# Four pooling projections among the last value products, pooling products three pairs behind, one gated pair ahead of another

## The chip, the cores and the metric

The kernel runs on the 8 cores of one Trainium2 chip. Each core computes one of the 8 sequences of the batch by itself, with the same program and without any exchange. The metric is the time on the device in microseconds (us) of the slowest core.

## The reference, cut to what matters

Two layers over x of 2048 positions and 2048 channels; each is x + RMSNorm(Mixer(RMSNorm(x))).

```python
# layer 0
q, k, v, u, g = split(h @ w_in)                  # 1024 each, g 2048
a  = stick_breaking_attention(q, k, v)           # 8 heads of 128
po = multiscale_pool(u, pool_w, pool_scale)      # 4 groups of 256 channels, windows 2, 4, 8, 16
x  = x + rms_norm((concat([a, po]) * silu(g)) @ w_out, ln_post)
# pooling, per group: (mean of the trailing window - token) @ pool_w[group] * pool_scale
# layer 1
hc, bc, cc, ga, gb, g = split(h @ w_in)          # 1024 each, g 2048
c_out = bc * conv3(cc * hc)
d = conv31(ga * sigmoid(gb)) + dconv_b
d = silu(layer_norm(d))
x = x + rms_norm((concat([c_out, d]) * silu(g)) @ w_out, ln_post)
```

## The kernel before, in words

There is one program per engine, each an order written out by hand; the engines meet at semaphores. The sequence is stored reversed and cut into four position groups of 512 columns (`tg` 3 to 0, 3 first). TensorE's results go to eight PSUM banks. A planner (`plan_fills`, line 125) walks through TensorE's order once, and gives each result its bank and the number of its fill and of its emptying in that bank. All programs look their waits up there: `full[b]` counts fills, `drained[b]` emptyings. A product waits until its bank has been emptied of the result before.

**Attention.** 320 steps (8 heads of 40), each up to 512 keys of a block of 128 queries. Step t on TensorE: the scores of step t (`scores`, bank t mod 3), the transposition of a short tile by TensorE (`turn_short`, bank 3), pieces of other projections put between (`UNITS`), and the value products of step t - 8 (`values`, line 552; banks 4 and 5). ScalarE takes a sigmoid (line 785), VectorE scans (line 993), GpSimd subtracts neighbours (line 1293). A full tile of 512 is then transposed by a DMA on SP's queue (line 1485), for which its value products wait. VectorE multiplies finished query groups with the gates (`gated`, line 1006). Behind step 319 come 8 more rounds that hold only what is left of transpositions and value products.

**Pooling.** A pair (group gi, position group tg) is two chunks of 128 channels. There are 16 pairs: for each tg the groups 3 and 0, then for each tg the groups 2 and 1. A chunk is a projection of 16 matmuls (`proj`, line 453) in one of banks 0 to 5. ScalarE moves it to a tile U (line 720). VectorE forms the window sums in gi + 1 additions (`pool_chunk`, line 1038) and the difference (lines 1048, 1052; one of six tiles Pt). A pair's product with `pool_w` (`pool_lin`, line 592) goes to banks 6 and 7, and VectorE scales and gates it out of them (line 1066). Before, TensorE does the product of a pair behind the projections of the next pair, and VectorE evicts it behind the chunks of the next pair. The tail of a U tile is cleared or copied by GpSimd (lines 1336, 1340; `tail_done`), for which ScalarE waits. GpSimd begins with it once all value products are done (`av_done` 320), since U lies where attention's tiles were.

**First output product.** 16 rows of 128 positions, four products of 16 matmuls each (line 632), through the eight banks in turn. ScalarE and VectorE compute the two norms (lines 820 to 832 and 1095 to 1113). GpSimd adds the residual (line 1354) to a row that SP loads, and SP stores the row and transposes the normed row by DMA into the next layer's input (line 1509, `h1_in`).

**Gated chunks of layer 1.** 8 chunks; for each tg a pair of projections (`glu`), the gate's and the value's, in one of three bank pairs in turn, (4,5), (0,1), (2,3). ScalarE takes the sigmoid. VectorE multiplies into one buffer `dt` (line 1086), which SP stores as a whole (line 1541, `dz_out`) and loads back in another layout (line 1547) for the convolution (`conv`, line 652). The multiply of a later chunk waits until the store of the chunk before has landed. Between the multiplies of chunk 0 and of chunk 1 VectorE builds three filters (line 1127). The weights of a chunk are loaded by GpSimd's queue (line 1251) into one of two buffers; the second one lies where the first output weights were.

Of the kernel before, what the change touches and what calls it, by code (L numbers as in the profile page):

```python
# [19 lines left out]
N_STEPS = 8 * STEPS_A_HEAD  # L20
# [24 lines left out]
def attention_steps():  # L45

    steps = []
    for h in range(8):
        for ro, qi in enumerate(x for p in range(8) for x in (p, 15 - p)):
            n = 2048 - 128 * qi  # L50
            for c in range((n + 511) // 512):
                nn = min(512, n - 512 * c)
                steps.append(dict(h=h, q=qi, c=c, n=nn, i0=128 * qi + 512 * c, id=len(steps), first=(c == 0),
                                  last=(512 * c + nn == n), row=ro % 2, chunks=(n + 511) // 512))
    return steps
# [28 lines left out]
    return 2 + ((3 - tg) * 4 + cc) % 6  # L84


STEPS = attention_steps()
UNITS = units_by_step(STEPS)
POOL_ORDER = [(pas, tg, gi) for pas in range(2) for tg in (3, 2, 1, 0) for gi in ((3, 0), (2, 1))[pas]]
POOL_CHUNKS = [(gi, cc, tg) for pas, tg, gi in POOL_ORDER for cc in range(2)]  # L90
CHUNK_AT = {key: m for m, key in enumerate(POOL_CHUNKS)}
GLU_BANKS = ((4, 5), (0, 1), (2, 3))
GS_OF = (0, 1, 2, 0, 1, 2, 0, 1)
ORDER1 = list(range(8, 16)) + list(range(8))
# [31 lines left out]
def plan_fills():  # L126

    f = Fills()
    ring = {"n": 0}

    def turn(lo, hi):
        b = lo + ring["n"] % (hi - lo)
        ring["n"] += 1
        return b

    for q in range(4):
        f.add(("gpre", q), 4 + q)
    for n in range(16):
        f.add(("tr", n, 0), 0)
        f.add(("tr", n, 1), 1)  # L140
        if n == 4:
            for cc in range(4):
                f.add(("g", 0, cc, 3), g0_bank(cc, 3))
        if n >= 8:
            cc, tg = n % 4, 4 - n // 4
            f.add(("g", 0, cc, tg), g0_bank(cc, tg))
    for cc in range(4):
        f.add(("g", 0, cc, 0), g0_bank(cc, 0))
    for u, (tg, cc) in enumerate((t, c) for t in (3, 2) for c in range(4)):
        f.add(("g", 1, cc, tg), (2 + u) % 8)  # L150
    ring["n"] = 2
    for tg in (1, 0):
        for cc in range(4):
            f.add(("g", 1, cc, tg), turn(0, 8))
    for cc in range(4):
        for tg in (3, 2, 1, 0):
            f.add(("g", 2, cc, tg), turn(4, 8))
    pj = {"n": 0}

    def piece(u):  # L160
        if u[0] == "g3" or u[3] == 0:
            f.add(u[:3], 6 + pj["n"] % 2)
            pj["n"] += 1

    for u in head_units(0):
        piece(u)
    for t in range(N_STEPS + LV):
        if t < N_STEPS:
            f.add(("z", t), t % 3)
        for s in turned(t):  # L170
            if s["n"] < 512:
                f.add(("at", s["id"]), 3)
        for u in UNITS[t]:
            piece(u)
        if t >= LV:
            s = STEPS[t - LV]
            if s["first"] and s["q"] in (0, 4, 15, 11):
                f.add(("av", s["h"], s["q"] // 4), 4 if s["q"] < 8 else 5, by_full=False)
    late = None
    for pas, tg, gi in POOL_ORDER:  # L180
        for cc in range(2):
            f.add(("u", gi, cc, tg), turn(0, 6))
        if late:
            for oc in range(2):
                f.add(("pl", *late, oc), 6 + oc)
        late = (gi, tg)
    glu_n = {"n": 0}

    def glu(c, tg):
        b1, b2 = GLU_BANKS[glu_n["n"] % 3]  # L190
        glu_n["n"] += 1
        f.add(("sg", c, tg), b1)
        f.add(("ga", c, tg), b2)

    for n in range(16):
        for dg in range(4):
            f.add(("o0", n, dg), turn(0, 8))
            if n == 0 and dg == 1:
                for oc in range(2):
                    f.add(("pl", *late, oc), 6 + oc)  # L200
    for tg in (3, 2, 1, 0):
        glu(0, tg)
    for c in range(1, 8):
        for k, tg in enumerate((3, 2, 1, 0)):
            glu(c, tg)
            for gg in convs_behind(c, k):
                f.add(("cv", gg), 6 + gg % 2)
    for g in range(4):
        f.add(("cv", 24 + g), 6 + g % 2)
    for c in range(8):  # L210
        for tg in (3, 2, 1, 0):
            if c == 1 and tg == 2:
                f.add(("ln", 0), 6)
                f.add(("ln", 1), 7)
            f.add(("h", c, tg), turn(0, 6))
            if c == 0 and tg < 3:
                for gg in (28,) if tg == 2 else (29,) if tg == 1 else (30, 31):
                    f.add(("cv", gg), 6 + gg % 2)
    for c in range(8):
        for tg in (3, 2, 1, 0):  # L220
            for j in range(4):
                f.add(("s", c, tg, j), turn(0, 8))
    for n in range(16):
        for dg in range(4):
            f.add(("o1", n, dg), turn(0, 8))
    return f


def build():
# [27 lines left out]
    with ExitStack() as st:  # L257
# [189 lines left out]
        def tensor_program():  # L447
# [123 lines left out]
            for t in range(N_STEPS + LV):  # L571
                if t < N_STEPS:
                    scores(STEPS[t])
                for s in turned(t):
                    if s["n"] < 512:
                        turn_short(s)
                for u in UNITS[t]:
                    piece(u)
                if t >= LV:
                    values(STEPS[t - LV])  # L580

# [14 lines left out]
            late = None  # L596
            for pas, tg, gi in POOL_ORDER:
                if tg == 3:
                    T.wait_ge(wu_in[gi], 64 if gi in (3, 0) else 16)
                for cc in range(2):  # L600
                    proj(("u", gi, cc, tg), wu[gi], cc * 128, R0, tg)
                if late:
                    pool_lin(*late)
                late = (gi, tg)


            def glu(c, tg):
# [8 lines left out]
            for n in range(16):  # L616
                i = 15 - n
                if n % 4 == 0:
                    for oc in range(2):
                        b, f, d = FL["pl", 1, 3 - n // 4, oc]  # L620
                        T.wait_ge(drained[b], d)
                for dg in range(4):
                    if n == 0:
                        if dg == 0:
                            T.wait_ge(wo0h_in[0], 16)
                            T.wait_ge(wo0h_in[1], 16)
                        else:
# [7 lines left out]
                    if n == 0 and dg == 1:  # L635
                        pool_lin(*late)
            for tg in (3, 2, 1, 0):
                glu(0, tg)


            def conv(gg):
# [14 lines left out]

            for c in range(1, 8):
                for k, tg in enumerate((3, 2, 1, 0)):
                    glu(c, tg)
# [272 lines left out]
        def vector_program():  # L932
# [134 lines left out]
                                           op1=MUL).then_inc(drained[b], 1)  # L1067

            V.wait_ge(fm_in, 16)
            late = None  # L1070
            for pas, tg, gi in POOL_ORDER:
                for cc in range(2):
                    pool_chunk(CHUNK_AT[gi, cc, tg], gi, cc, tg)
                if late:
                    pool_lin(*late)
                late = (gi, tg)


            def glu(c, tg):
# [10 lines left out]
            for n in range(16):  # L1090
                s4, rs, ss = 32 + 4 * (n % 4), 64 + 2 * (n % 4), 80 + 2 * (n % 4)
                if n == 0:
                    pool_lin(*late)
                V.wait_ge(osq_done, 4 * n + 4)
                V.tensor_reduce(out=stat[:, rs:rs + 1], in_=stat[:, s4:s4 + 4], axis=mybir.AxisListType.X,
                                op=ADD).then_inc(osum_done, 1)
# [152 lines left out]
        def gpsimd_program():  # L1249
# [417 lines left out]
```

## Time and profile before

| | |
|---|---|
| median of 3 runs | 2146.88 us (2143.65 to 2526.62) |
| profiled execution | 2144.68 us, span of its slowest core 2143.6 us |
| spans of the eight cores | 2135.0 to 2143.6 us |
| TensorE busy | 2097.3 us, 98% of the span, 10960 matmuls |
| VectorE busy | 994.2 us, 46% |
| ScalarE busy | 637.2 us, 30% |
| GpSimd busy | 605.9 us, 28% |
| chain that ended last | PE 91%, DMA 4%, each other engine 1% or less |

PE is TensorE's matmuls, PEld its weight loads, DVE is VectorE, ACT ScalarE, POOL GpSimd, SP the engine that issues most DMAs. Lines such as L453 are lines of the kernel. All times are of the slowest core of one profiled execution. In a timeline row, the first number is the start in the span and the second the duration of that many instructions in a row; a matmul's end is modelled, and the next one starts 0.16 us before it. Behind an idle stretch the row says in brackets how long the engine was idle and what released it. The granted clock is a share of TensorE's full clock.

### The profile page before, as it was taken

The numbers are of one execution on the slowest core, as the hardware profiler recorded it, in microseconds if no ns is written. First come the engines' busy times: TensorE is split into PE (matmuls) and PEld (weight loads), VectorE is DVE, ScalarE is ACT, GpSimd is POOL, SyncE is SP. The second block draws the span as 40 slices with busy tenths as digits, with TensorE's granted clock in tenths as the row PEclk, the third lists the DMA queues.
The fourth block names the chain that finished last, engine by engine and source line by source line (L and its number), as shares of the span: only waits on it lengthen the run. The fifth ranks groups of instructions, "written<-read, shape, count | busy, mean of one in ns | idle before, by whom it ended". The sixth has DMA issues, their size and how long they took to land.

```text
span 2143.6 us, 32391 instructions; the slowest of 8 cores (2135.0 to 2143.6 us)
## 1 busy us (share of the span) xinstructions
PE 2097.3 (98%) x10960; PEld 1022.0 (48%) x10960; DVE 994.2 (46%) x1190; ACT 637.2 (30%) x1298; POOL 605.9 (28%) x651
## 2 busy tenths in 40 slices
PE   5999999999999999999999999999999999999998
PEld 3544455555555444444445555544444444444443
DVE  5500177787777678444434433556323332322222
ACT  4511255555454311233322222443000000012221
POOL 0000066666666501233323433400000000003333
PEclk9999999999999999999999999999999999999999
DMA  9441176766667527777764334574422223364444
GB/s 274 122 69 30 16 104 102 101 103 100 96 99 106 80 40 133 152 199 197 196 172 118 93 84 118 105 197 150 79 40 40 40 40 54 67 116 157 150 146 157
DMA packets 228946, 238.14 MB, mean 111 GB/s; under 512 B 177073, under 2 KB 204209, under 8 KB 213041
## 3 DMA queue, kind: packets, MB, share of 16 engines
q1 hardware_dynamic: 205650, 164.25, 29.1%
q0 software_dynamic: 23136, 71.83, 21.4%
q8 instruction: 92, 1.51, 0.3%
q14 instruction: 68, 0.56, 0.1%
HBM read 215.58 MB, written 50.33 MB: 124 GB/s over the span
## 4 chain that ended last, share of the span: by engine, by line
PE 91%; DMA 4%; SPq 1%; POOL 1%; DVE 1%; issue 1%; ACT 1%; POOLq 0%; DVEq 0%; ACTq 0%
PE ps L453 62%; PE ps L632 10%; PE ps L711 10%; DMA ATt<-At 2%; PE ps L565 2%; PE ps L535 2%; PE ps L652 2%; POOL At L1293 1%; SPq L1485 1%; PE ps L592 1%; DMA wg<-w0g 1%; PE ps L465 1%; DMA xq<-x 1%; PE ps L544 0%; DVE Cr L993 0%
## 5 line engine op out<-in xcount | busy, mean ns | idle before, releaser
L453 PE MATMUL ps<-R,w1s 128*128 128x512 bf16 x2048 | 442.2, 379 | 0.0
L453 PE MATMUL ps<-R,wh 128*128 128x512 bf16 x1536 | 378.0, 380 | 0.0
L1293 POOL TENSOR_TENSOR At<-Cr 128x512 bf16<-128x512 f32 (+3 forms) x320 | 288.4, 912 | 272.3 <-DVE Cr L993 227.8
L453 PE MATMUL ps<-R,wg 128*128 128x512 bf16 x1536 | 338.0, 380 | 0.0
L453 PEld LDWEIGHTS ps<-R,w1s 128*128 128x128 bf16 x2048 | 200.4, 98 | 241.6
L453 PEld LDWEIGHTS ps<-R,wg 128*128 128x128 bf16 x1536 | 149.4, 98 | 175.4 <-issue 1.4
L453 PE MATMUL ps<-R,w1c 128*128 128x512 bf16 x1024 | 224.3, 379 | 1.5 <-DMA R<-xn 1.5
L993 DVE TENSOR_TENSOR_SCAN Cr<-ps,Cr,msk 128x512 f32<-128x512 f32 (+2 forms) x192 | 207.9, 1083 | 34.5 <-ACT ps L785 15.4
L453 PEld LDWEIGHTS ps<-R,wh 128*128 128x128 bf16 x1536 | 146.2, 98 | 136.9 <-issue 0.5
L785 ACT ACTIVATE ps<-ps 128x512 f32<-128x512 f32 (+3 forms) x320 | 165.2, 521 | 151.5 <-PE ps L535 150.7
L993 DVE TENSOR_TENSOR_SCAN Cr<-ps,msk 128x512 f32<-128x512 f32 (+3 forms) x128 | 143.1, 1119 | 103.6 <-ACT ps L785 86.2
L632 PE MATMUL ps<-R,R 128*128 128x512 bf16 x768 | 168.5, 379 | 0.0
L453 PEld LDWEIGHTS ps<-R,w1c 128*128 128x128 bf16 x1024 | 98.6, 98 | 119.4 <-issue 2.0
L1442 POOL TENSOR_TENSOR xr<-xr,tmp 128x512 f32<-128x512 f32 x62 | 76.8, 1270 | 175.3 <-DVE tmp L1233 148.0
L1354 POOL TENSOR_TENSOR xr<-xr,tmp 128x512 f32<-128x512 f32 x64 | 79.0, 1267 | 150.3 <-DVE tmp L1106 87.6
L565 PEld LDWEIGHTS ps<-ATt,Vt 128*128 128x128 bf16 x1088 | 85.4, 98 | 70.4 <-issue 6.0
L632 PEld LDWEIGHTS ps<-R,R 128*128 128x128 bf16 x768 | 75.1, 98 | 90.7
L565 PE MATMUL ps<-ATt,Vt 128*128 128x128 bf16 x1088 | 112.0, 219 | 3.1 <-DMA ATt<-At 3.1
L453 PE MATMUL ps<-R,wu 128*128 128x512 bf16 x512 | 114.5, 383 | 0.0
L711 PE MATMUL ps<-wo,Ry 128*128 128x512 bf16 x512 | 113.1, 379 | 0.0
L711 PE MATMUL ps<-R,Ry 128*128 128x512 bf16 x512 | 113.1, 379 | 0.0
L535 PE MATMUL ps<-kT,qT 128*128 128x512 bf16 (+3 forms) x320 | 111.1, 348 | 0.1
(130 smaller groups left out, 1809.6 us busy)
## 6 DMA issues: line engine op xcount, KB each, us to landing
xr<-x SPq DMA_DIRECT2D x16, 1024.0 KB, 7.9
x1s<-xr SPq DMA_DIRECT2D x16, 1024.0 KB, 4.7
w1s<-w1s POOLq DMA_DIRECT2D x8, 2048.0 KB, 15.3
xr<-x1s SPq DMA_DIRECT2D x16, 1024.0 KB, 6.7
out<-xr SPq DMA_DIRECT2D x15, 1024.0 KB, 4.7
wh<-w0h POOLq DMA_DIRECT2D x32, 384.0 KB, 5.7
xt<-x SPq DMA_DIRECT2D x8, 1024.0 KB, 14.9
xq<-x SPq DMA_DIRECT2D x8, 1024.0 KB, 16.3
```

Source lines behind the costliest of these rows:

```text
L453: ins = T.matmul(banks[b], lhsT=w[:, dc, c0:c0 + 128], rhs=src[:, dc, tg * 512:(tg + 1) * 512], start=(dc == 0), stop=(dc == 15))
L465: ins = T.transpose(pv[:, q * 128:(q + 1) * 128], src[:, (hf * 8 + q) * 128:(hf * 8 + q + 1) * 128], identb[:])
L535: T.matmul(banks[b][:, 0:n], lhsT=qT[P][:, q0:q0 + 128], rhs=kT[P][:, i0:i0 + n], start=True, stop=True).then_inc(full[b], 1)
L565: ins = T.matmul(banks[bv][:, co:co + 128], lhsT=Vt[P][:, b0 + j, :], rhs=at[:, j * 128:(j + 1) * 128], start=(s["first"] and j == 0), sto ...
L632: ins = T.matmul(banks[b], lhsT=y0(fc, i * 128, (i + 1) * 128), rhs=wo0(dg, fc), start=(fc == 0), stop=(fc == 15))
L652: ins = T.matmul(banks[b][:, e * US:(e + 1) * US], lhsT=w[:, e, du * 128:(du + 1) * 128].bitcast(F32R), rhs=z[:, e, du:du + US].bitcast(F3 ...
L711: ins = T.matmul(banks[b], lhsT=y1(fi, i * 128, (i + 1) * 128), rhs=wo1(dg, ORDER1[fi]), start=(fi == 0), stop=(fi == 15))
L785: A.activation(out=banks[b][:, 0:n], in_=banks[b][:, 0:n], func=AF.Sigmoid, scale=-QSCALE).then_inc(sig_done, 1)
L993: V.tensor_tensor_scan(out=C[:, 512 * c + 1:512 * c + 1 + n], data0=banks[b][:, 0:n], data1=m[:, 0:n], initial=C[:, 512 * c:512 * c + 1] i ...
L1293: G.tensor_tensor(out=At[t % 5][:, 0:n], in0=C[:, 512 * c:512 * c + n], in1=C[:, 512 * c + 1:512 * c + 1 + n], op=SUB).then_inc(sub_done, 1)
L1354: G.tensor_tensor(out=xr0[n % 2][:, sl], in0=xr0[n % 2][:, sl], in1=tmp0[dg % 2][:], op=ADD).then_inc(add_done, 1)
L1442: G.tensor_tensor(out=xr1[n % 3][:, sl], in0=xr1[n % 3][:, sl], in1=tmp1[dg % 2][:], op=ADD).then_inc(padd_done, 1)
```

## The change

In the rounds behind attention's last step, TensorE does the projections of the first two pooling pairs (groups 3 and 0, position group 3), one ahead of the value products of each of four rounds, in banks 0 to 3. The remaining projections go on through banks 0 to 5 from bank 4. On TensorE and VectorE the product of a pair comes behind the projections, or the chunks, of the third pair after it; the last three products stand behind the second, third and fourth product of the first output row. VectorE evicts these three ahead of the row's statistics. The gated pair of chunk 1 for position group 3 is done between the pairs of chunk 0 for groups 1 and 0, on TensorE alone. GpSimd issues the load of chunk 1's weights behind the first product of the last output row, ahead of that row's additions.

```diff
+O0_RING = 2
+POOL_PAIRS = [(gi, tg) for pas, tg, gi in POOL_ORDER]
+EARLY_U = [("u", gi, cc, 3) for gi in (3, 0) for cc in range(2)]
+POOL_LATE = 3
...
@@ plan_fills
+        if t == N_STEPS:
+            ring["n"] = 0
+        if N_STEPS <= t < N_STEPS + 4:
+            f.add(EARLY_U[t - N_STEPS], turn(0, 6))
...
@@ tensor_program, attention steps
+                if N_STEPS <= t < N_STEPS + 4:
+                    kind, gi, cc, tg = EARLY_U[t - N_STEPS]
+                    if cc == 0:
+                        T.wait_ge(wu_in[gi], 64)
+                    proj(("u", gi, cc, tg), wu[gi], cc * 128, R0, tg)
                 if t >= LV:
                     values(STEPS[t - LV])
...
@@ tensor_program, pooling
-            for pas, tg, gi in POOL_ORDER:
...
+            for k, (gi, tg) in enumerate(POOL_PAIRS):
                 for cc in range(2):
-                    proj(("u", gi, cc, tg), wu[gi], cc * 128, R0, tg)
-                if late:
-                    pool_lin(*late)
-                late = (gi, tg)
+                    if ("u", gi, cc, tg) not in EARLY_U:
+                        proj(("u", gi, cc, tg), wu[gi], cc * 128, R0, tg)
+                if k >= POOL_LATE:
+                    pool_lin(*POOL_PAIRS[k - POOL_LATE])
...
@@ tensor_program, output rows and gated chunks
-                    if n == 0 and dg == 1:
-                        pool_lin(*late)
-            for tg in (3, 2, 1, 0):
-                glu(0, tg)
+                    if n == 0 and dg >= 4 - POOL_LATE:
+                        pool_lin(*POOL_PAIRS[12 + dg])
+            for c, tg in ((0, 3), (0, 2), (0, 1), (1, 3), (0, 0)):
+                glu(c, tg)
...
                 for k, tg in enumerate((3, 2, 1, 0)):
-                    glu(c, tg)
+                    if (c, tg) != (1, 3):
+                        glu(c, tg)
...
@@ vector_program
+            for k, (gi, tg) in enumerate(POOL_PAIRS):
                 for cc in range(2):
                     pool_chunk(CHUNK_AT[gi, cc, tg], gi, cc, tg)
-                if late:
-                    pool_lin(*late)
-                late = (gi, tg)
+                if k >= POOL_LATE:
+                    pool_lin(*POOL_PAIRS[k - POOL_LATE])
...
                 if n == 0:
-                    pool_lin(*late)
+                    for k in range(16 - POOL_LATE, 16):
+                        pool_lin(*POOL_PAIRS[k])
...
@@ gpsimd_program
             for n in range(16):
+                if n == 15:
+                    behind_fill(("o0", 15, 0))
+                    load(w1ct[1][:], w1c[1], w1c_in[1])
...
-            behind_fill(("o0", 15, 3))
-            load(w1ct[1][:], w1c[1], w1c_in[1])
```

The planner's loops change in the same way as TensorE's.

## Rows read from the trace of the kernel before

**Rows 1.** Page, part 1: busy time, share of the span and instructions of TensorE.

```profile
PE 2097.3 (98%) x10960; PEld 1022.0 (48%) x10960; DVE 994.2 (46%) x1190; ACT 637.2 (30%) x1298; POOL 605.9 (28%) x651
```

**Rows 2.** TensorE's waits over the span: us in total, times, longest.

```profile
PE ps L565 <- DMA ATt<-At: 3.1, 4, 1.1
...
PE ps L453 <- DMA R<-xn: 1.5, 1, 1.5
```

**Rows 3.** Timeline, TensorE, end of attention: start, duration (us), what [idle before <- releaser].

```profile
746.92 0.38 PE L565 MATMUL ps<-ATt,Vt 128*128 128x128 bf16 x4 [0.98 <-DMA ATt<-At]
...
748.38 0.53 PE L565 MATMUL ps<-ATt,Vt 128*128 128x128 bf16 x4 [1.09 <-DMA ATt<-At]
...
748.71 15.55 PE L453 MATMUL ps<-R,wu 128*128 128x512 bf16 x64
```

**Rows 4.** Stretches: us, busy times of PE, PEld, DVE, ACT, POOL; granted clock; DMA.

```profile
749.00:750.00 1.00, 1.00 (x4) 0.30 (x3) 0.69 (x1) 0.00 (x0) 1.00 (x6) 0.50 0.00 0
...
2132.00:2134.00 2.00, 1.68 (x8) 0.59 (x6) 0.00 (x0) 0.17 (x1) 0.00 (x0) 1.00 1.01 426
...
2136.00:2138.00 2.00, 0.00 (x0) 0.00 (x0) 2.00 (x3) 0.00 (x0) 1.15 (x1) 0.92 0.01 4
```

**Rows 5.** Timeline, VectorE, end of attention and first four pooling pairs.

```profile
743.15 1.28 DVE L993 TENSOR_TENSOR_SCAN Cr<-ps,Cr,msk 128x512 f32<-128x512 f32 x1
...
746.06 0.68 DVE L1006 TENSOR_TENSOR R<-ps,R 128x512 bf16<-128x512 f32 x1
...
754.70 0.71 DVE L1038 TENSOR_TENSOR PA<-U 128x526 f32<-128x526 f32 x1 [4.98 <-ACT U L720]
...
763.46 0.69 DVE L1038 TENSOR_TENSOR PA<-U 128x512 f32<-128x512 f32 x1
...
767.18 1.41 DVE L1066 SCALAR_TENSOR_TENSOR R<-ps,fm_s,R 128x512 bf16<-128x512 f32 x2
...
769.44 0.71 DVE L1038 TENSOR_TENSOR PA<-U 128x526 f32<-128x526 f32 x1 [0.86 <-ACT U L720]
...
777.31 1.40 DVE L1066 SCALAR_TENSOR_TENSOR R<-ps,fm_s,R 128x512 bf16<-128x512 f32 x2
...
778.63 0.68 DVE L1038 TENSOR_TENSOR PA<-U 128x512 f32<-128x512 f32 x1
...
782.15 1.40 DVE L1066 SCALAR_TENSOR_TENSOR R<-ps,fm_s,R 128x512 bf16<-128x512 f32 x2
```

**Rows 6.** Timeline, TensorE, pooling: a pair's products, two projections, products.

```profile
764.10 1.03 PE L592 MATMUL ps<-Pt,pw 128*128 128x512 bf16 x4
...
764.96 7.07 PE L453 MATMUL ps<-R,wu 128*128 128x512 bf16 x32
...
771.87 1.03 PE L592 MATMUL ps<-Pt,pw 128*128 128x512 bf16 x4
```

**Rows 7.** Timeline, TensorE, first gated chunk (six projections) and on.

```profile
1095.62 20.88 PE L453 MATMUL ps<-R,w1c 128*128 128x512 bf16 x96
...
1118.02 27.79 PE L453 MATMUL ps<-R,w1c 128*128 128x512 bf16 x128 [1.52 <-DMA R<-xn]
```

**Rows 8.** Timeline, VectorE: the multiplies of pairs (1,3) and (1,2).

```profile
1138.45 2.06 DVE L1086 TENSOR_TENSOR dt<-ps,sig 128x512 fp32r<-128x512 f32 x2 [7.70 <-DMA dz<-dt]
```

**Rows 9.** DMA issues, us to landing: whole span, 1110 to 1145, 1085 to 1112.

```profile
dz<-dt SPq DMA_DIRECT2D x8, 1024.0 KB, 4.2
...
dz<-dt SPq DMA_DIRECT2D x1, 1024.0 KB, 11.6
...
xr<-x SPq DMA_DIRECT2D x1, 1024.0 KB, 7.8
```

**Rows 10.** Timeline, last output row of the first layer: SP, GpSimd, VectorE.

```profile
1090.21 0.33 SPq L1448 DMA_DIRECT2D xr<-x  x1
...
1098.54 4.94 POOL L1354 TENSOR_TENSOR xr<-xr,tmp 128x512 f32<-128x512 f32 x4 [8.88 <-DVE tmp L1106]
...
1099.90 0.75 DVE L1106 SCALAR_TENSOR_TENSOR tmp<-ps,stat,gpost 128x512 f32<-128x512 f32 x1 [0.85 <-POOL xr L1354]
```

More of the change, by code:

```diff
@@ L178, in plan_fills, with pl @@
                 f.add(("av", s["h"], s["q"] // 4), 4 if s["q"] < 8 else 5, by_full=False)
-    late = None
-    for pas, tg, gi in POOL_ORDER:
+    def pl(k):
+        for oc in range(2):
+            f.add(("pl", *POOL_PAIRS[k], oc), 6 + oc)
+    for k, (gi, tg) in enumerate(POOL_PAIRS):
         for cc in range(2):
-            f.add(("u", gi, cc, tg), turn(0, 6))
-        if late:
-            for oc in range(2):
-                f.add(("pl", *late, oc), 6 + oc)
-        late = (gi, tg)
+            if ("u", gi, cc, tg) not in EARLY_U:
+                f.add(("u", gi, cc, tg), turn(0, 6))
+        if k >= POOL_LATE:
+            pl(k - POOL_LATE)
+    ring["n"] = O0_RING
     glu_n = {"n": 0}
@@ L197, in plan_fills @@
             f.add(("o0", n, dg), turn(0, 8))
-            if n == 0 and dg == 1:
-                for oc in range(2):
-                    f.add(("pl", *late, oc), 6 + oc)
-    for tg in (3, 2, 1, 0):
-        glu(0, tg)
+            if n == 0 and dg >= 4 - POOL_LATE:
+                pl(12 + dg)
+    for c, tg in ((0, 3), (0, 2), (0, 1), (1, 3), (0, 0)):
+        glu(c, tg)
     for c in range(1, 8):
         for k, tg in enumerate((3, 2, 1, 0)):
-            glu(c, tg)
+            if (c, tg) != (1, 3):
+                glu(c, tg)
             for gg in convs_behind(c, k):
@@ L594, in pool_lin @@
                     ins.then_inc(full[b], 1)
[L596 to L599, printed above, removed]
+            for k, (gi, tg) in enumerate(POOL_PAIRS):
+                if tg == 3 and gi in (2, 1):
+                    T.wait_ge(wu_in[gi], 16)
                 for cc in range(2):
-                    proj(("u", gi, cc, tg), wu[gi], cc * 128, R0, tg)
-                if late:
-                    pool_lin(*late)
-                late = (gi, tg)
+                    if ("u", gi, cc, tg) not in EARLY_U:
+                        proj(("u", gi, cc, tg), wu[gi], cc * 128, R0, tg)
+                if k >= POOL_LATE:
+                    pool_lin(*POOL_PAIRS[k - POOL_LATE])
             def glu(c, tg):
@@ L634, in tensor_program @@
                     ins.then_inc(full[b], 1)
-                    if n == 0 and dg == 1:
-                        pool_lin(*late)
-            for tg in (3, 2, 1, 0):
-                glu(0, tg)
+                    if n == 0 and dg >= 4 - POOL_LATE:
+                        pool_lin(*POOL_PAIRS[12 + dg])
+            for c, tg in ((0, 3), (0, 2), (0, 1), (1, 3), (0, 0)):
+                glu(c, tg)
             def conv(gg):
@@ L658, in tensor_program @@
                 for k, tg in enumerate((3, 2, 1, 0)):
-                    glu(c, tg)
+                    if (c, tg) != (1, 3):
+                        glu(c, tg)
                     for gg in convs_behind(c, k):
@@ L1069, in vector_program @@
             V.wait_ge(fm_in, 16)
-            late = None
-            for pas, tg, gi in POOL_ORDER:
+            for k, (gi, tg) in enumerate(POOL_PAIRS):
                 for cc in range(2):
                     pool_chunk(CHUNK_AT[gi, cc, tg], gi, cc, tg)
-                if late:
-                    pool_lin(*late)
-                late = (gi, tg)
+                if k >= POOL_LATE:
+                    pool_lin(*POOL_PAIRS[k - POOL_LATE])
             def glu(c, tg):
```

## The prediction

> **What bounds the kernel now.** I read the busy times first: TensorE is busy 98% of the span [rows 1]. So an edit on another engine counts only where TensorE comes to wait for it or stops waiting. Next TensorE's own waits, to see which pauses the change can reach: the last products of attention wait for transposed tiles (the row adds two such waits elsewhere), and the first gated chunk waits 1.5 us for a transposed block [rows 2]. The timeline of the attention's end then gives the sizes, 0.98 and 1.09 us [rows 3], and the granted clock shows what follows: it is 0.50 behind those pauses [rows 4], that is 1.2 instead of 2.4 GHz. The first 64 pooling matmuls start at 748.71 and the product behind them at 764.10, 15.39 us, where two pairs of projections at full clock take 2 x 6.91 = 13.82 [rows 3, 6]: 1.57 us more. So what there is to win is 0.98 + 1.09 + 1.57 + 1.52 = **5.2 us**. The rest of the reading is on what the change makes TensorE wait for.
>
> **Part 1, four pooling projections among the last value products.** They use banks 0 to 3, whose scores are long read, so they can run where the pauses were, and the two late tiles land behind 13.8 us of them. Gain: 3.64 us. They cost no matmul, since the same four come out of the pooling stage. But their results cannot be moved out of the banks: the tiles U lie on attention's buffers, and GpSimd clears their tails, for which ScalarE waits, only after the last value product. Call its end X. X now has four projections (13.8 us) more ahead of it, while VectorE still starts on the first pooling chunk about 1 us behind X (tails cleared, one eviction, an estimate).
>
> A new small wait: the fifth projection takes bank 4, out of which VectorE has only just been let to multiply the next-to-last query group. That multiply takes 0.68 us [rows 5]; with 0.1 us to start and 0.1 back it is 0.9, against 0.3 to 0.4 of value products left to issue: take **0.5 us** (0 to 0.7).
>
> **Part 2, pooling products three pairs behind.** In VectorE's program the eviction of a pair's product still stands behind the chunks of the current pair. The products use banks 6 and 7 alone, so the product that follows the projections of pair k needs an eviction that stands behind the chunks of pair k-1, as before: the larger distance frees nothing there. VectorE's times [rows 5]: pair 0 8.8 us (754.70 to 763.46), pair 1 3.7 (to 767.18), pair 2 7.9 (769.44 to 777.31), pair 3 3.0 (778.63 to 782.15, less 0.5 of waiting); a pair of evictions 1.4. So it begins to evict the first product at X + 1.0 + 8.8 + 3.7 + 7.9 + 3.0 = X + 24.4 and returns the banks at X + 25.2 and X + 25.9. TensorE starts at X + 0.5, has three pairs of projections (6.91 us each) and one pair of products (0.86) to do [rows 6], and stands before the second product at X + 22.1: it stops for 3.1 us, and the second bank makes it 3.4. It is done with the next projections at X + 33.3. VectorE, free at X + 25.8, needs 7.9 for pair 4 and gives the banks at X + 34.5 and X + 35.2; the third product ends at X + 35.6, where without waits it would end at X + 30.8. Together **4.8 us**. After that pair 5 (3.0 us) gives VectorE its lead back (X + 38.9 against X + 42.5), and from there two pairs cost it 7.9 + 3.0 + 2 x 1.4 = 13.7 us and TensorE 2 x 7.77 = 15.5. If the clock falls in the first stop, the slow spell runs into time in which TensorE would stop again, so I add nothing for it. Ends: 0, if VectorE starts some 5 us sooner than I think, and 6.4, if the clock falls at the second stop.
>
> Behind the first output row three products now stand instead of one, the last of them right before bank 6 is needed. Its eviction takes 0.7 us (767.18, two of them [rows 5]) and 0.2 of wake-ups, against 0.43 us of the other half product: **0.5 us** (0 to 0.7). In the same row VectorE's statistics come 1 us later and SP issues the second norm's weights about 8 us later; no bank is wanted back from that row for one more row of output (13.8 us).
>
> **Part 3, the second gated chunk's pair ahead.** The 1.52 us wait goes [rows 2, 7], as the block then has 6.9 us more to land. For this GpSimd issues the second chunk's weights (1 MB) ahead of its last additions instead of behind them (1098.54 + 4.94 = 1103.5 [rows 10]); it is free for that one row of output earlier, at 1103.5 - 13.8 = 1089.7. That puts them beside SP's load of the last residual row, issued at 1090.21 and 7.8 us in flight, so there at 1098.0, for an addition that starts at 1098.54 [rows 9, 10]. I have no row of this load beside a weight load. The nearest is the 1 MB store of the first gated chunk, 11.6 us beside one and 4.2 us as the median of eight [rows 9]. With 11.6 us the row lands at 1101.8 and the additions start 3.3 us late. VectorE's third multiply of that row waits for the first addition; it moves from 1099.90 [rows 10] to 1103.2 and frees bank 0 at 1104.0. TensorE wants it for the second gated pair at 1095.62 + 6.91 = 1102.53 [rows 6, 7]: a stop of **1.5 us** (0 if the load is no slower; 3 if it is slower by half again).
>
> The larger item is on the banks. The gated pairs, named (chunk, position group), go through three bank pairs in turn. Before, the pair (1,1) reused those of (0,0); now it reuses those of (1,3), which VectorE may empty only after the store of the whole first chunk has landed, and that store starts after (0,0). VectorE's order has not changed. In the trace (0,0) ends at 1118.02 + 6.91 = 1124.93 [rows 6, 7]; the store, 11.6 us [rows 9], lets VectorE multiply (1,3) at 1138.45, one of two in 2.06 us [rows 8], so the bank comes back at 1139.6, 14.65 us behind (0,0). Before, 24.2 us of projections lay between; now only (1,2) and half of (1,1), 10.36 us. New stop: **4.3 us** (0 if the store takes its median, as VectorE is then held only by the filters it builds; 5.3 if 1 us longer). The weight load that slowed the store is still issued at the same moment, so I take 11.6.
>
> A stop of that length has a clock price. Row first: after the kernel's last matmul, which ends 2133.7, the clock is full until 2137.8 (a mean of 0.92 over 2136 to 2138) [rows 4], so 4.1 us; 4.3 us is nearest to that. I add one slow spell of **1.6 us** (0 to 1.6). The Trainium skill, "TensorE: Matmul & The Clock Gate", section "Why this matters for your kernels", speaks against this change more broadly: it advises to leave no long pauses between bursts of matmuls, as the clock goes back to half. Read for the shorter stops as well, that rule would make the sum the last-but-one rival below; the trace bears it out for the two pauses of 1 us [rows 3, 4] and not for the 1.52 us before (0,0), whose 128 matmuls run at their usual distance [rows 7].
>
> **Sum.** Won 5.2; lost 0.5 + 4.8 + 0.5 + 1.5 + 4.3 + 1.6 = 13.2; net 8.0 us. The profiled execution took 2144.68 us (span 2143.6 and 1.1 around it), 0.1% under the median of 2146.88. Forecast: 2144.7 + 8.0 = **2152.7 us**, 0.4% slower. A measurement of this kernel can tell about 2% from no change, so the verdict would be "same".
>
> **Rivals.**
> *The transfers are not slowed* (store 4.2 us, load 7.8). Then 1.5, 4.3 and 1.6 go: 2145.3 us. For it: all later stores land so. Against it: the same weight load is issued within a microsecond of the store. Chance 0.20.
> *Faster: only the pauses close.* If VectorE is ahead at the second pooling product, the 4.8 goes as well; with the two small waits 2140.5 us. It turns on VectorE's start: 5 us earlier than X + 1.0 is enough. Against it: it cannot have U before X. Chance 0.10.
> *Pooling runs on, the gated chunk stops:* 2147.9 us, chance 0.08.
> *More slow spells.* The clock falls at the shorter stops too, at the third pooling product and at the second gated pair: 2 x 1.6 more, 2155.9 us. For it: here two pauses of one microsecond were followed by a spell [rows 3, 4]. Against it: the pause of 1.52 us was not [rows 7]. Chance 0.12.
> *The early projections do not fill the pause*, because a bank is late: the 3.64 stays lost, 2156.3 us. Against it: VectorE's scan of the very last scores ends at 743.15 + 1.28 = 744.4 [rows 5], before even the first of the four. Chance 0.03.
>
> **Numbers.** Forecast 0.47 (own range 2149 to 2156). 2144 to 2158 takes in all but the faster rival and a tail beyond the slow ones. No row prices anything near 43 us, so within 2% gets 0.97, faster 0.01, slower 0.02.
>
> **What would show it.** Right: no wait for the transposed tiles and full clock at the end of attention; TensorE waiting for VectorE's product evictions before the second and third pooling products (3 us and 1 to 2 us); a wait of about 4 us for the multiply of (1,3) inside (1,1); no wait for the transposed block. Wrong: an unbroken run of TensorE from the last value product through the pooling stage, a store of the first chunk in 4 to 5 us, or a new wait outside these stages.

## The result and the profile after

The changed kernel takes 2162.42 us (median of 5 runs, 2156.95 to 2575.61), the kernel before 2145.27 us over as many runs: a ratio of 1.0067, 95% interval 1.005 to 1.0084, so about 14 us slower. The ratios leave out runs in which the chip held the clock of some cores down; medians and ranges in this document contain them. The profiled execution took 2156.95 us and is the fastest of the changed kernel's five. Its slowest core is core 2; before, it was core 7. Cores reach the changed stages up to 8 us apart (in the kernel before) for reasons ahead of them, so I compare kernels by one **stretch**: on each core, from the start of attention's last gate matmul to the start of the first convolution matmul. Both kernels do the same work in it. Before it is 399.9 us (the upper median of eight cores, as in all that follows; 398.4 to 401.2), changed 415.8 us (412.8 to 417.4).

The page of the changed kernel gives its span and busy times. The span of the slowest core is 12.3 us longer. TensorE's busy time cannot be set against [rows 1]: the trace holds 10747 of the 10960 matmuls that both kernels do.

```profile
span 2155.9 us, 32178 instructions; the slowest of 8 cores (2148.1 to 2155.9 us)
...
PE 2089.0 (97%) x10747; PEld 1022.3 (47%) x10960; DVE 994.2 (46%) x1190; ACT 635.2 (29%) x1298; POOL 608.1 (28%) x651
```

TensorE's waits, over the span (us in total, times, longest), are where most of the time went. Line 464 is a projection, 608 a pooling product, 647 the output product:

```profile
PE ps L464 <- DVE tmp L1121: 5.4, 1, 5.4
PE ps L464 <- DVE dt L1100: 4.5, 1, 4.5
PE ps L608 <- DVE R L1082: 3.5, 1, 3.5
...
PE ps L647 <- DVE R L1082: 0.6, 1, 0.6
PE ps L464 <- DVE R L1022: 0.5, 1, 0.5
```

The wait of the first gated chunk for the transposed block [rows 2] is gone, and five waits have come. The timeline of TensorE shows each in its place (start, duration, what, idle before it):

```profile
755.52 1.11 PE L576 MATMUL ps<-ATt,Vt 128*128 128x128 bf16 x17
757.13 13.97 PE L464 MATMUL ps<-R,wu 128*128 128x512 bf16 x63 [0.50 <-DVE R L1022]
770.94 1.03 PE L608 MATMUL ps<-Pt,pw 128*128 128x512 bf16 x4
...
782.41 1.86 PE L608 MATMUL ps<-Pt,pw 128*128 128x512 bf16 x4 [3.54 <-DVE R L1082]
784.07 9.08 PE L464 MATMUL ps<-R,wu 128*128 128x512 bf16 x31
792.99 1.03 PE L608 MATMUL ps<-Pt,pw 128*128 128x512 bf16 x4
...
800.98 0.81 PE L608 MATMUL ps<-Pt,pw 128*128 128x512 bf16 x3
...
888.69 3.61 PE L647 MATMUL ps<-wo,R 128*128 128x512 bf16 x16 [0.57 <-DVE R L1082]
...
1108.37 1.86 PE L464 MATMUL ps<-R,w1c 128*128 128x512 bf16 x4 [5.41 <-DVE tmp L1121]
1110.45 38.04 PE L464 MATMUL ps<-R,w1c 128*128 128x512 bf16 x168 [0.22 <-issue]
1152.95 5.30 PE L464 MATMUL ps<-R,w1c 128*128 128x512 bf16 x16 [4.46 <-DVE dt L1100]
```

The last value products run together as one piece and the pauses of [rows 3] have gone. What stands out besides the idle times are durations: four product matmuls in 1.86 us instead of 1.03, two projections in 9.08 instead of 7.07 [rows 6], one projection in 5.30 instead of 3.62. The granted clock of single microseconds (the third number from the right; TensorE's busy time is the second number) says why. It is at half (1.2 GHz) behind each of the three longer pauses:

```profile
779.00:780.00 1.00, 0.00 (x0) 0.00 (x0) 0.77 (x2) 0.56 (x1) 0.31 (x1) 1.00 0.00 0
783.00:784.00 1.00, 1.00 (x3) 0.40 (x3) 0.90 (x2) 0.00 (x0) 0.00 (x0) 0.50 0.00 0
...
1109.00:1110.00 1.00, 1.00 (x3) 0.29 (x2) 0.45 (x1) 0.00 (x0) 1.00 (x2) 0.50 0.07 16
1154.00:1155.00 1.00, 1.00 (x4) 0.30 (x2) 0.00 (x0) 0.00 (x0) 0.00 (x0) 0.50 1.00 276
```

VectorE's side of the pooling wait is the next view. It starts the first chunk 1.08 us after the last value product ends (756.63 to 757.71), where before it came 5.79 us after that end (748.91 to 754.70 [rows 3, 5]), since its projections still had to be done. It evicts the first products only at 781.52, and the second ones at 790.83:

```profile
757.71 0.71 DVE L1054 TENSOR_TENSOR PA<-U 128x526 f32<-128x526 f32 x1
...
781.52 1.40 DVE L1082 SCALAR_TENSOR_TENSOR R<-ps,fm_s,R 128x512 bf16<-128x512 f32 x2
...
790.83 1.40 DVE L1082 SCALAR_TENSOR_TENSOR R<-ps,fm_s,R 128x512 bf16<-128x512 f32 x2
```

The largest wait is the end of a chain through GpSimd and VectorE. Their timelines and the DMA issues (KB each, us to landing) answer to [rows 8, 9, 10]: the residual row now takes 15.4 us to land where it took 7.8, the additions start at 1106.11, and VectorE's third multiply of the row waits 8.15 us for the first of them. The last row below is the other end: VectorE waits for the first chunk's store before it multiplies (1,3):

```profile
1089.87 0.58 POOL L1266 DMA_DIRECT2D w1c<-w1c  x1
...
1106.11 4.92 POOL L1372 TENSOR_TENSOR xr<-xr,tmp 128x512 f32<-128x512 f32 x4 [15.66 <-DMA xr<-x]
...
1107.47 0.75 DVE L1121 SCALAR_TENSOR_TENSOR tmp<-ps,stat,gpost 128x512 f32<-128x512 f32 x1 [8.15 <-POOL xr L1372]
...
1151.74 2.06 DVE L1100 TENSOR_TENSOR dt<-ps,sig 128x512 fp32r<-128x512 f32 x2 [7.95 <-DMA dz<-dt]
```

```profile
xr<-x SPq DMA_DIRECT2D x1, 1024.0 KB, 15.4
...
dz<-dt SPq DMA_DIRECT2D x1, 1024.0 KB, 11.9
```

### The profile page after: what moved, and what is told of

Read it like the earlier page. It is cut to its first block, busy times and chain, and to the rows that moved or that the text cites. A ratio compares the mean times of both kernels' runs of the same rounds, so it can differ in the third digit from the quotient of the medians.

```text
span 2155.9 us, 32178 instructions; the slowest of 8 cores (2148.1 to 2155.9 us)
## 1 busy us (share of the span) xinstructions
PE 2089.0 (97%) x10747; PEld 1022.3 (47%) x10960; DVE 994.2 (46%) x1190; ACT 635.2 (29%) x1298; POOL 608.1 (28%) x651
## 4 chain that ended last, share of the span: by engine, by line
PE 91%; DMA 3%; DVE 2%; issue 1%; POOL 1%; ACT 1%; SPq 0%; DVEq 0%; ACTq 0%; POOLq 0%
PE ps L464 63%; PE ps L727 10%; PE ps L647 10%; PE ps L576 3%; PE ps L546 2%; PE ps L667 2%; DVE Cr L1009 1%; DMA xr<-x 1%; PE ps L608 1%; DMA wg<-w0g 1%; DMA xq<-x 1%; DMA dz<-dt 1%; PE ps L476 1%; PE ps L555 1%; DVE PA L1054 0%
## 5 line engine op out<-in xcount | busy, mean ns | idle before, releaser
L464 PE MATMUL ps<-R,wh 128*128 128x512 bf16 x1490 | 369.9, 379 | 2.5
L1009 DVE TENSOR_TENSOR_SCAN Cr<-ps,Cr,msk 128x512 f32<-128x512 f32 (+2 forms) x192 | 208.0, 1083 | 29.4 <-ACT ps L801 10.4
```

What stands on the lines that cost most here:

```text
L464: ins = T.matmul(banks[b], lhsT=w[:, dc, c0:c0 + 128], rhs=src[:, dc, tg * 512:(tg + 1) * 512], start=(dc == 0), stop=(dc == 15))
L1009: V.tensor_tensor_scan(out=C[:, 512 * c + 1:512 * c + 1 + n], data0=banks[b][:, 0:n], data1=m[:, 0:n], initial=C[:, 512 * c:512 * c + 1] i ...
```

## The experiments

Theory: three independent causes. VectorE's start on pooling hangs on the last value product, so four early projections put TensorE too far ahead of it. The early weight load slows the residual row that is loaded beside it. The moved gated pair shortens the way to a bank that waits for the first chunk's store. The rivals stand with each run. Stretches are upper medians over cores whose granted clock was 0.994 or more, all eight unless said:

| kernel | stretch, us | range |
|---|---|---|
| before | 399.9 | 398.4 to 401.2 |
| changed | 415.8 | 412.8 to 417.4 |
| load_back | 408.7 | 406.1 to 410.3 |
| order_back (4 cores) | 409.8 | 405.2 to 411.0 |
| first_pair_early (6 cores) | 408.9 | 404.2 to 413.0 |
| defer_third | 409.9 | 408.8 to 410.9 |
| late3_only | 401.2 | 399.4 to 404.4 |
| before_load | 406.1 | 401.3 to 407.9 |
| load_after_row | 409.1 | 405.5 to 421.0 |
| half_early | 409.7 | 405.7 to 413.7 |
| best2 | 397.9 | 396.6 to 402.0 |
| best1 | 396.2 | 396.1 to 396.2 |

### load_back: the weight load behind the additions again

```diff
             for n in range(16):
-                if n == 15:
-                    behind_fill(("o0", 15, 0))
-                    load(w1ct[1][:], w1c[1], w1c_in[1])
...
+            behind_fill(("o0", 15, 3))
+            load(w1ct[1][:], w1c[1], w1c_in[1])
```

> The changed kernel with one thing undone: GpSimd issues the second gated chunk's weights behind the last output row's additions again. Theory (the weight load slows the load of the last residual row, and the additions wait for that row): the residual row lands in 7 to 8 us instead of 15.4, the pause of 5.4 us before the second gated pair goes and the 1.9 us of half clock behind it too, about 7 us faster than the changed kernel; the 4.5 us wait inside pair (1,1) stays. Rival (the pause comes from the new order of TensorE's gated pairs or from its banks): the pause stays at about 5 us and the time does not move.

The stretch falls by 7.1 us. On the slowest core the residual row lands in 8.7 us (first fence, DMA issues; 7.3 to 9.1 on the eight) and no wait for its multiply is left; the store's 4.5 us stays. The ratio to the kernel before, 1.0047 with an interval from 0.9978 to 1.0115, separates nothing; the stretches do. The late load has a price of its own with the new order of the pairs: on two cores TensorE waits for the second chunk's weights, 0.5 us on core 7 and 1.4 us on core 2 (second fence).

```profile
xr<-x SPq DMA_DIRECT2D x1, 1024.0 KB, 8.7
```

```profile
1116.59 24.33 PE L464 MATMUL ps<-R,w1c 128*128 128x512 bf16 x112 [1.43 <-DMA w1c<-w1c]
```

This run showed one more thing, in TensorE's timeline on core 0, where the clock did not fall in pooling:

```profile
779.73 1.25 PE L608 MATMUL ps<-Pt,pw 128*128 128x512 bf16 x4 [3.54 <-DVE R L1082]
780.82 7.07 PE L464 MATMUL ps<-R,wu 128*128 128x512 bf16 x31
789.03 1.25 PE L608 MATMUL ps<-Pt,pw 128*128 128x512 bf16 x4 [1.15 <-DVE R L1082]
```

The third product waits too, 1.15 us, and the projections between take their usual 7.07. On core 2 of the changed kernel they took 9.08 and no wait followed. From the first product to the fourth, less three undisturbed rounds of 7.77 us, the loss is 5.5 to 5.8 us on six of the changed kernel's cores and 6.7 on the other two, cores 2 and 7, whose half clock lasted about twice as long. On core 0 of this run, with the second wait and no half clock, it is 5.7: a spell of the shorter length takes the place of the second wait, a long one goes beyond it.

### order_back: TensorE's gated pairs in the old order

```diff
-            for c, tg in ((0, 3), (0, 2), (0, 1), (1, 3), (0, 0)):
-                glu(c, tg)
+            for tg in (3, 2, 1, 0):
+                glu(0, tg)
...
-                    if (c, tg) != (1, 3):
-                        glu(c, tg)
+                    glu(c, tg)
```

> The changed kernel with one thing undone: TensorE does the gated pairs in the order of before; the early weight load stays. Theory (pair (1,1) waits because it reuses the banks of (1,3), which wait for the store of the first chunk): the 4.5 us wait and its 1.8 us of half clock go, about 6 us faster; the 5.4 us pause before the second pair stays; the wait for the transposed block does not come back, because that pause gives it time. Rival (the second pause is a consequence of the first): both go or both stay.

On the four cores with a granted clock of 0.996 or more the stretch falls by about 6 us. On core 1, TensorE's timeline shows the pause before the second pair (2.8 us here) and behind it six pairs without a break, the first convolution included:

```profile
1099.23 7.07 PE L463 MATMUL ps<-R,w1c 128*128 128x512 bf16 x32
1109.08 41.60 PE L463 MATMUL ps<-R,w1c 128*128 128x512 bf16 x192 [2.77 <-DVE tmp L1119]
1150.33 2.73 PE L666 MATMUL ps<-Z,Wd 128*128 128x256 f32 x20
```

The two pauses are independent: here the second is gone and the first stays, in load_back it is the other way round. With the old order no wait for the transposed block came back. The time of this kernel (ratio to before 1.0141, interval 1.0074 to 1.0208) is set by cores whose granted clock was 0.982 or 0.983, and says nothing of the order.

### first_pair_early: two early projections instead of four

```diff
-EARLY_U = [("u", gi, cc, 3) for gi in (3, 0) for cc in range(2)]
+EARLY_U = [("u", gi, cc, 3) for gi in (3,) for cc in range(2)]
...
```

> The changed kernel with two early projections instead of four (the first pair alone), the rest of the change kept. Theory (VectorE starts on pooling only behind the last value product, so each early projection moves TensorE 3.45 us ahead of it; the product distance is not the cause): TensorE's wait for the product evictions (3.5 us) goes, and its 2.8 us of half clock and the 0.5 us before the fifth projection, about 6.8 us faster; the two pauses at the end of attention stay away. Rival (the distance of three pairs makes the products collide in banks 6 and 7): the wait stays at about 3.5 us.

The stretch falls by 6.9 us, and no core waits for a product's eviction in pooling. (The ratio of the times to before, 1.0117, 1.0011 to 1.0224, is set by a core with a granted clock of 0.983.) TensorE's timeline on core 0 has no idle time from the value products on: 24 of them in one piece, six projections at full clock, then the first product:

```profile
745.54 1.50 PE L576 MATMUL ps<-ATt,Vt 128*128 128x128 bf16 x24
746.88 20.88 PE L464 MATMUL ps<-R,wu 128*128 128x512 bf16 x94
767.60 1.03 PE L608 MATMUL ps<-Pt,pw 128*128 128x512 bf16 x4
```

### late3_only: the distance of three pairs without early projections

```diff
-EARLY_U = [("u", gi, cc, 3) for gi in (3, 0) for cc in range(2)]
+EARLY_U = [("u", gi, cc, 3) for gi in () for cc in range(2)]
...  gated pairs and weight load as in the kernel before
```

> Of the change only the distance of three pairs between projections and products is kept; no early projections, gated pairs and weight load as before. I compare the stretch from the last gate projection of attention to the first convolution, a median over undisturbed cores: 399.9 us before, 415.8 changed. Theory (the wait in pooling comes from VectorE's late start, not from the distance): no wait at the second pooling product, only the 0.6 us before the second output row; the pauses at the end of attention are back; stretch 400 to 401 us. Rival (the distance makes the products collide in banks 6 and 7): a wait of 3 us or more in pooling, 403 us or more.

The stretch is 401.2 us, 0.2 above what I expected at most and 1.3 over before. Of that, 0.6 us is the wait ahead of the second output row. The rest fits the half clock at attention's end, worth 1.6 us: five of the eight cores had it here, two of eight before. The wait for the transposed block, 0.2 to 2.4 us, makes the spread. No pooling product waits. The distance is not the cause. On its slowest core the pauses of attention are back, and then pooling runs without a break:

```profile
745.21 0.38 PE L575 MATMUL ps<-ATt,Vt 128*128 128x128 bf16 x4 [0.96 <-DMA ATt<-At]
746.66 0.38 PE L575 MATMUL ps<-ATt,Vt 128*128 128x128 bf16 x4 [1.06 <-DMA ATt<-At]
746.89 29.47 PE L463 MATMUL ps<-R,wu 128*128 128x512 bf16 x128
776.20 1.03 PE L607 MATMUL ps<-Pt,pw 128*128 128x512 bf16 x4
```

### defer_third: the third chunk's weights held until the reloads have landed

```diff
             behind_fill(("ga", 0, 0))
+            G.wait_ge(z_in[0][3], 16)
             load(w1ct[0][:], w1c[2], w1c_in[0])
```

> The changed kernel, but GpSimd issues the third gated chunk's weights only when the first chunk's four reloads have landed. Theory (the store of the first chunk is slow only because this weight load runs beside it): the store lands in 4 to 5 us instead of 11.9, the 4.5 us wait inside pair (1,1) and its 1.8 us of half clock go, about 6 us faster; the weights still come in time. Rival (the store is slow by itself, as the first of its kind, or VectorE is held by the filters it builds): the store stays near 10 us or the wait stays above 3 us.

The stretch falls by 5.9 us, and is within 408.8 to 410.9 us on all eight cores. The store lands in 3.8 us (DMA issues from 1115 us on; 3.8 to 4.3 on the eight cores, 10.4 to 12.1 in the changed kernel), the wait inside (1,1) is gone, and no wait for weights comes. So the store is not slow by itself; the load beside it makes it so.

```profile
dz<-dt SPq DMA_DIRECT2D x1, 1024.0 KB, 3.8
...
w1c<-w1c POOLq DMA_DIRECT2D x1, 1024.0 KB, 9.4
```

### before_load: the early weight load alone, in the kernel before

```diff
             for n in range(16):
+                if n == 15:
+                    behind_fill(("o0", 15, 0))
+                    load(w1ct[1][:], w1c[1], w1c_in[1])
...
-            behind_fill(("o0", 15, 3))
-            load(w1ct[1][:], w1c[1], w1c_in[1])
```

> The kernel before with one thing moved: the second gated chunk's weights are issued ahead of the last output row's additions. Theory (that transfer alone slows the residual row): a pause of 3 to 6 us before the second gated pair and a spell of half clock behind it, no wait for the transposed block any more, stretch 404 to 407 us against 399.9. Rival (it needs the new order of the gated pairs): stretch as before, within 1 us.

The load alone brings the pause, 3.4 to 5.4 us by core, and the stretch is 6.2 us above before. Not all of that is the load's: six of the eight cores had the half clock at attention's end here, two of eight before, which is worth 1.6 us on a core. On the slowest core the row lands in 15.4 us again, and the TensorE row shows the pause:

```profile
1096.35 7.07 PE L453 MATMUL ps<-R,w1c 128*128 128x512 bf16 x32
1108.77 21.57 PE L453 MATMUL ps<-R,w1c 128*128 128x512 bf16 x86 [5.36 <-DVE tmp L1106]
```

### load_after_row and half_early: bytes beside the row, or the order on GpSimd

```diff
-                if n == 15:
-                    behind_fill(("o0", 15, 0))
-                    load(w1ct[1][:], w1c[1], w1c_in[1])
                 G.wait_ge(xr0_io[n % 2], 32 * (n // 2) + 16)
+                if n == 15:
+                    behind_fill(("o0", 15, 0))
+                    load(w1ct[1][:], w1c[1], w1c_in[1])
```

> The changed kernel, but GpSimd issues the second gated chunk's weights only once the last residual row has landed; it still does so ahead of the row's additions, as in the change. Theory (the pause before the second gated pair is the two transfers side by side): the row lands in 7 to 9 us, the pause is gone, stretch 408 to 410 us (415.8 changed, 408.7 with the load behind the additions). Rival (GpSimd, held up by issuing the load ahead of its additions, starts them late): a pause of 3 us or more stays, stretch 413 us or more.

On six cores the pause is gone and the row lands in 7.2 to 8.2 us, with the load still ahead of the additions on GpSimd: not the order on the engine, but the transfers side by side. On cores 4 and 5 a pause of 4.9 and 8.1 us stood there nevertheless, though the last row landed in 7.6 and 8.4 us. GpSimd's timeline on core 5 shows it waiting for the row before it issues the load, so that load did not cause it. The delay is older: the second fence has the load of an earlier row, issued at 1025.84 and landed in 10.7 us (first row), and GpSimd's additions waiting for it. On these two cores three such loads from 1010 us on took 9.8 to 10.7 us, where they took 7.2 to 7.8 on core 3. SP issues a row's load only behind the store of the row before, so the lateness is handed down to the last row, whose load was issued at 1101.85 instead of 1092.68 (core 3). What slowed those earlier loads is open.

```profile
1110.87 0.58 POOL L1266 DMA_DIRECT2D w1c<-w1c  x1 [9.58 <-DMA xr<-x]
1111.48 4.92 POOL L1372 TENSOR_TENSOR xr<-xr,tmp 128x512 f32<-128x512 f32 x4
```

```profile
xr<-x SPq DMA_DIRECT2D x1, 1024.0 KB, 10.7
...
1036.78 4.94 POOL L1372 TENSOR_TENSOR xr<-xr,tmp 128x512 f32<-128x512 f32 x4 [11.51 <-DMA xr<-x]
```

`half_early` splits the load:

```diff
-                    load(w1ct[1][:], w1c[1], w1c_in[1])
+                    load(w1ct[1][:, 0:8, :], w1c[1][:, 0:8, :], w1c_half)
...
+            load(w1ct[1][:, 8:16, :], w1c[1][:, 8:16, :], w1c_in[1])
```

> The changed kernel with only half of the second gated chunk's weights (0.5 MB) issued at the early place, the other half behind the additions. Theory (the transfers share the DMA engines, so what the row loses goes with the bytes beside it): the residual row lands half-way between 8 us (no weight load beside it) and 15.5 us (1 MB beside it), at 11 to 13 us, the pause is 1 to 3 us instead of 5.4, stretch 409.5 to 412.5 us. Rival (a row beside any weight load waits for the whole of it or is slowed by a fixed time): 14 us or more and a pause of 4 us or more.

With half the bytes the row lands in 10.1 to 12.1 us on seven cores and the pause is 0 to 2.1 us; on core 0 it lands in 12.7 us and the pause is 3.2. The median stretch is 409.7. So the row takes 7.3 to 9.1 us without the load (load_back), 10.1 to 12.7 with 0.5 MB and 15.0 to 16.1 with 1 MB beside it (changed kernel): the loss goes with the bytes.

### best2 and best1: what the parts are worth without their waits

`best2` keeps the first pair early with the distance of three, and has the gated pairs and the load of before.

> Only the first pair early (two projections) with the distance of three pairs; gated pairs and weight load as before. Theory: the two pauses at the end of attention go and no wait in pooling replaces them, 0.6 us is paid before the second output row, the wait of about 1 us for the transposed block stays: stretch 397.5 to 398.8 us against 399.9 before, so 1 to 2 us faster than before. Rival: VectorE's later start costs a wait elsewhere in pooling and the stretch stays at 400 us or more.

The stretch is 397.9 us, 2.0 under before. The wait for the transposed block varied from 0.3 to 3.9 us between its cores, so it makes the spread; on the two cores where it was longest, 3.2 and 3.9 us, the clock fell behind it. The ratio of 0.9983 (0.9938 to 1.0029) cannot tell it from no change.

`best1` has the first pair early, the distance of three, (1,3) ahead of (0,0), the load behind the additions, and the third chunk's weights held back.

> Only the first pair early, the second gated chunk's pair ahead as in the change, its weight load behind the additions again, and the third chunk's weights held until the first chunk's reloads have landed. Theory: all four waits that the change made go except 0.6 us before the second output row, and the wait for the transposed block goes: stretch 396.5 to 398 us, 2 to 3 us under before. Rival (the second chunk's weights, issued late, or the third's, held back, now come too late for their pairs): a wait for weights of 1 us or more in the gated chunks, stretch 398.5 us or more.

396.1 to 396.2 us on every core: 3.7 under before, 19.6 under the changed kernel, and a little better than I expected. Its median is 2141.32 us, the ratio to before 0.997 (0.9941 to 0.9999): 0.3% under the kernel before, by an interval that only just leaves out no change. TensorE's timeline on the slowest core shows what the change was after: seven gated pairs (224 matmuls) without a break up to the convolution.

```profile
753.58 1.50 PE L576 MATMUL ps<-ATt,Vt 128*128 128x128 bf16 x24
754.92 20.88 PE L464 MATMUL ps<-R,wu 128*128 128x512 bf16 x96
775.64 1.03 PE L608 MATMUL ps<-Pt,pw 128*128 128x512 bf16 x4
...
1094.08 48.51 PE L464 MATMUL ps<-R,w1c 128*128 128x512 bf16 x224
1142.24 2.73 PE L667 MATMUL ps<-Z,Wd 128*128 128x256 f32 x20
```

## Why the prediction was right or wrong

The sign and the places of the waits were as forecast, except that the stop at the third pooling product came only in load_back, on two cores where the clock stayed up; but the time lies above the range: 2162.4 against 2144 to 2158, 14 us slower by the ratio against 8. Two terms of the sum were much too small, the residual row's stop and the half clock, and the pooling term by a little. Term by term, changed kernel, core 2:

| term | forecast | measured |
|---|---|---|
| won: pauses and spell at attention's end, block | 5.2 | 4.4 (core 2 had 2.0, 1.7 and 0.7 to win) |
| fifth projection | 0.5 | 0.50 |
| second and third pooling products | 4.8 | 6.7 (5.5 to 5.8 on six cores) |
| second output row | 0.5 | 0.57 |
| second gated pair, residual row | **1.5** | **5.4** |
| pair (1,1), first chunk's store | 4.3 | 4.46 |
| half clock in the gated chunks | **1.6** | **3.6** |
| net | 8.0 | 16.9 |

The measured net agrees with the stretches of core 2, 400.3 before and 417.2 after. The 2.0 us spell behind the second gated pair is 1108.37 to 1148.33 (1110.45 + 38.04, less the modelled 0.16) less eleven projections of 3.455 us; the 1.7 behind (1,1) is 5.30 less 3.62.

**The residual row, the step that failed.** The mechanism, the chain over GpSimd and VectorE to bank 0 and the place were right. The size came from the nearest row, a store that took 11.6 us beside a weight load, and that was the wrong start: that store takes 4.2 us as the median of eight [rows 9] and 3.8 to 4.3 without the load (defer_third), the row 7.8 without it, with the store of the row before issued half a microsecond ahead of it (1089.73, against 1090.21 [rows 10]). The load is to be added to what already shares the time, not put in its place. With 4.2 to 11.6, 1 MB of weights costs 7.4 us; 7.8 + 7.4 = 15.2, and 15.4 was measured. My upper bound, a stop of 3 us, was too low by the same error.

**The clock.** I counted one spell, behind the wait of 4.3 us, because its length was nearest to the idle time after which the clock fell at the end of the kernel (4.0 us by single microseconds, where I read 4.1). Since the pause before the second gated pair was 4.9 to 6.4 us on the changed kernel's cores instead of 1.5, it drew a spell on all eight. The Trainium skill, "TensorE: Matmul & The Clock Gate", section "Why this matters for your kernels", warns of pauses between bursts; the traces agree where the pause is long (eight of eight here, and five of eight behind the store's wait, 2.9 to 4.7 us), and the same traces have 3.54 us in pooling with a spell on all eight cores of the changed kernel and on six of eight of load_back. In pooling I had argued that a spell would be absorbed by the wait to come; that holds within 1 us on six cores, while a spell of about twice the length on cores 2 and 7 went beyond it. So the rival of more slow spells, to which I gave 0.12, was right that the clock would fall at more than one stop, and its argument against itself, the pause of 1.52 us without a spell, said little about stops two to four times as long.

**What held.** X + 1.0 for VectorE's start (1.08 measured); a first stop of 3.1 and 3.4 with the second bank (3.54); the second of 1.2 (1.15, where the clock stayed up); that the distance frees nothing, and costs only the 0.6 us before the second output row (late3_only); the 11.6 us of the store (11.9), its cause (3.8 without the load beside it) and the bank it holds up; the two small waits. The rival of undisturbed transfers needed what defer_third and load_back had to build.

**What stays open.** The profiled run of the changed kernel, 2156.95 us, lies inside my range, and that is luck. The stretch grew by 15.9 us, but the part ahead of it, which the change leaves alone, happened to be short in that execution: 735.8 to 740.7 us by core, against 736.7 to 744.6 in the kernel before and up to 746.1 in best1. Behind the stretch both kernels take 998.0 to 998.4 us on every core. Three other runs were 2158.48 to 2163.74 us. A part ahead as long as in the other traces could bring about 5 us of that, and the waits above, which differ by 1 to 2 us between cores, a part too; those runs were not traced, so the cause of the last 5.5 us up to the median is open.

## What to carry to other kernels

Work put into a pause is free only if its results can leave: ask what empties the bank, and what that engine's start hangs on; here two early projections close the pause and four open a longer one. A transfer moved earlier is to be priced against what flies there: add the time it cost another transfer to the flight that is there already, and follow who waits for that one. Where one engine is 98% busy, as here, a pause of several microseconds is to be counted with the slow clock behind it, 1.7 to 2.8 us a spell on core 2 of the changed kernel. Moving one result ahead of another also moves the reuse of its bank: here that cost 2.9 to 4.7 us by core until the store was freed of the load beside it.

## What the runs showed of the hardware

A weight load of 1 MB by GpSimd beside transfers by SP costs them by its bytes. The residual row takes 7.1 to 9.1 us without it (before, load_back, load_after_row on six cores), 10.1 to 12.7 with half of it (half_early) and 12.8 to 16.6 with all of it (the runs with the early load). The first chunk's store takes 3.8 to 4.3 us without it (defer_third) and 10.4 to 12.1 with it (changed kernel).

The clock's fall is not settled by the length of one pause. After 3.54 us of idling it fell on all eight cores of five runs and on six of eight in load_back. After two pauses of 1 us with four short matmuls between them it fell on two of eight cores in the kernel before, on five of eight in late3_only and on six of eight in before_load. After 2.08 us it fell on none, after 2.4 us on both cores of late3_only that had it, after 2.53 us in best2 not. The spell in pooling lasted about twice as long on cores 2 and 7 of the changed kernel as on its other six.
